# A two-layer sequence model and a mixture block on one core: the half z tile ahead of a step's products, and splits freed tile by tile

**Profile.** How to read it: one execution, slowest core, us unless ns; L and a number is a source line. 1 busy time by engine, 2 the same in 40 slices (tenths; PEclk the granted TensorE clock), 3 DMA queues, 4 the chain that set the end, 5 groups by cost and what they waited for, 6 DMA issues and landing times.

```text
span 3159.1 us, 53191 instructions
## 1 busy us (share of the span) xinstructions
PE 3027.4 (96%) x21120; PEld 2393.2 (76%) x21120; DVE 1342.0 (42%) x2103; ACT 1158.6 (37%) x1576; POOL 1663.1 (53%) x1364
## 2 busy tenths in 40 slices
PE   7889999999899999999998989999999999998997
PEld 5677778878678888888886867777777777776676
DVE  8798962120342221222212045454454454455612
ACT  4355543233442332323323254233233233234521
POOL 4565554444677777777763454344343353444242
PEclk9999999999999999999999999999999999998999
DMA  4566675232222222222221232222222222214522
GB/s 166 163 181 177 197 194 171 93 137 104 80 87 97 86 86 96 86 95 88 86 96 67 93 144 94 88 87 87 88 83 90 88 83 90 88 67 141 167 104 93
DMA packets 126976, 348.13 MB, mean 110 GB/s; under 512 B 59872, under 2 KB 62944, under 8 KB 96240
## 3 DMA queue, kind: packets, MB, share of 16 engines
q1 hardware_dynamic: 126832, 346.00, 33.1%
HBM read 306.33 MB, written 34.90 MB: 108 GB/s over the span
## 4 chain that ended last, share of the span: by engine, by line
PE 71%; issue 10%; POOL 10%; DVE 5%; ACT 3%; DMA 0%; POOLq 0%; SPq 0%; DVEq 0%; ACTq 0%
PE bank L185 21%; PE bank L187 19%; PE bank L186 19%; POOL wlo L167 8%; PE bank L1304 1%; PE bank L1322 1%; PE bank L1975 1%; ACT whi L162 1%; PE bank L1662 1%; PE bank L1673 1%; DVE g L1499 1%; PE bank L2015 1%; PE bank L2049 1%; PE bank L1313 1%; PE bank L1641 0%
## 5 line engine op out<-in xcount | busy, mean ns | idle before, releaser
L167 POOL TENSOR_TENSOR wlo<-wraw,whi 128x512 fp32r<-128x512 f32 (+2 forms) x908 | 1220.4, 1375 | 1256.7 <-ACT whi L162 1256.5
L185 PE MATMUL bank<-rhi,whi 128*128 128x512 f32 x3648 | 1483.0, 407 | 70.4 <-POOL wlo L167 38.5
L186 PE MATMUL bank<-rlo,whi 128*128 128x512 f32 x3648 | 1431.6, 392 | 0.0
L187 PE MATMUL bank<-rhi,wlo 128*128 128x512 f32 x3648 | 1431.4, 392 | 0.0
L185 PEld LDWEIGHTS bank<-rhi,whi 128*128 128x128 f32 x3648 | 690.3, 189 | 256.2 <-issue 63.7
L187 PEld LDWEIGHTS bank<-rhi,wlo 128*128 128x128 f32 x3648 | 690.5, 189 | 147.3
L186 PEld LDWEIGHTS bank<-rlo,whi 128*128 128x128 f32 x3648 | 691.8, 190 | 144.6 <-issue 11.8
L162 ACT ACTIVATE whi<-wraw 128x2048 fp32r<-128x2048 f32 (+2 forms) x230 | 434.0, 1887 | 506.0 <-PE bank L187 347.6
L1104 POOL TENSOR_TENSOR wraw<-wraw,vec 128x512 f32<-128x512 f32 x252 | 256.2, 1048 | 0.0
L928 DVE TENSOR_TENSOR ssum<-ssum,wk 128x512 f32<-128x512 f32 x28 | 20.2, 722 | 294.3 <-ACT wk L918 294.3
L918 ACT ACTIVATE wk<-bank 128x512 f32<-128x512 f32 x32 | 27.9, 872 | 235.9 <-PE bank L187 235.9
(11 more groups left out here) (367 smaller groups left out, 2974.6 us busy)
## 6 DMA issues: line engine op xcount, KB each, us to landing
wraw<-in_wall_dram SPq DMA_DIRECT2D x224, 1024.0 KB, 4.9
g<-in_bmat_dram SPq DMA_DIRECT2D x16, 512.0 KB, 3.9
g<-scr_e SPq DMA_DIRECT2D x128, 64.0 KB, 3.2
scr_a<-ssum SPq DMA_DIRECT2D x24, 256.0 KB, 2.8
g<-in_xp_dram SPq DMA_DIRECT2D x4, 1024.0 KB, 11.7
g<-in_cmat_dram SPq DMA_DIRECT2D x16, 256.0 KB, 7.1
scr_u<-wk SPq DMA_DIRECT2D x16, 256.0 KB, 2.4
scr_y<-wk SPq DMA_DIRECT2D x16, 256.0 KB, 3.2
```

Of the source, the lines that this page charges most:

```text
L167: ins = pool.tensor_tensor(wlo[:, slot, c], wraw[:, slot, c], whi[:, slot, c].bitcast(F32), ALU.subtract)
L185: pe.matmul(out[:, :], whk, rhi[:, k, :], start=(k == first), stop=False)
L186: pe.matmul(out[:, :], whk, rlo[:, k, :], start=False, stop=False)
L187: ins = pe.matmul(out[:, :], wlk, rhi[:, k, :], start=False, stop=(k == last))
```

**Old kernel.**

- median of 3 runs: 3160.45 us (3158.01 to 3162.83)
- the profiled execution: 3160.92 us, span 3159.1 us
- granted TensorE clock, mean: 0.982
- TensorE busy: 3027.4 us (96%)
- VectorE busy: 1342.0 us (42%)
- ScalarE busy: 1158.6 us (37%)
- GpSimd busy: 1663.1 us (53%)
- between 300 and 400 us: TensorE, VectorE: 95.41 us, 91.78 us

**Task.**

```python
def s5_ssm(u, ...):           # 128 groups of 16 channels, 64 complex states each
    # h_t = Abar h_{t-1} + Bbar u_t ;  y_t = Re(C h_t) + D u_t
    ...

def s5_layer(h, ...):
    u, z = jnp.split(rmsnorm(h, g_pre) @ w_in, 2, axis=-1)
    y = jax.nn.gelu(s5_ssm(u, ...))
    y = y * jax.nn.sigmoid(y @ w_glu + b_glu)
    y = y * jax.nn.silu(z)
    return h + rmsnorm(y @ w_out, g_post)

def fox_layer(h, ..., k, v, cum):
    q, z = jnp.split(rmsnorm(h, g_pre) @ w_in, 2, axis=-1)      # 16 heads of 128
    o = fox_attention(q, k, v, cum)                             # causal, softmax
    return h + rmsnorm((o * jax.nn.silu(z)) @ w_out, g_post)

def reference(x, ...):
    return second_block(first_block(x, ...), ...)
```

**Modification.** It moves, in each step, TensorE's half tile of z from behind the output and state products to a place ahead of most of them: behind the first half of the output products, ahead of the first half of the state products and of both second halves. In keeping with it, ScalarE and GpSimd split z's weights earlier in the step, and SyncE issues the step's u, B and E transfers ahead of others. One operand of the output coefficients is first copied to PSUM. The last state powers go from GpSimd to VectorE. Ahead of both output projections, all but the last of the 16 row blocks of activations are split while the tile before is still multiplied, each as soon as its old row block has been read. In the RWKV loop two filler matmuls of weights change places.

```diff
@@ tiles in use
+        ps_c = banks[7][:, 320:320 + GT * SC].rearrange("q (g c) -> q g c", g=GT)
@@ sp_step: u, dk, B and E transfers come ahead of z_store and of the Toeplitz transfers
-                z_store(sp, h + 3)
...
+            if u == 0:
+                z_store(sp, h + 3)
...
@@ dve_out
+            d.tensor_copy(ps_c, cq4[:, 1])
...
-                link(d.tensor_tensor(ta9, over_d(cq4[:, 1, hg], 9), over_c(pij[:, hg], 9), ALU.mult))
+                link(d.tensor_tensor(ta9, over_d(ps_c[:, hg], 9), over_c(pij[:, hg], 9), ALU.mult))
@@ dve_step
+                if lo == 0:
+                    d.wait_ge(e_rdy, E_STEPS - 6)
+                    state_powers(d, link, (4,))
+                    d.sem_inc(e_rdy, 6)
@@ pe_step: behind y_quarters(0), ahead of x_quarters(0)
+            if hi <= 15:
+                project(pe, z_tile(h), 1, range(u * KT // 2, (u + 1) * KT // 2))
             if has_x:
...
                 x_quarters(pe, 1, m["p"], ug[v]).then_inc(x_mm, 1)
-            if hi <= 15:
-                project(pe, z_tile(h), 1, range(u * KT // 2, (u + 1) * KT // 2))
@@ act_step: first in the step
+            if u == 0:
+                act.wait_ge(gemm, z_tile(h) - 1)
+                make_hi(act, z_tile(h), 1, slot_order(1, h + 2))
...
@@ pool_step
+            if u == 0 and lo > 0:
+                make_lo(pool, z_tile(h), 1)
+            if lo >= 1 and hi <= 16:
                 pool.wait_ge(ph_rnd, t + 1)
                 pool.tensor_tensor(m["ph"], m["ph"], sinb[v], ALU.subtract).then_inc(ph_rdy, 1)
-            if u == 0 and lo > 0:
-                make_lo(pool, z_tile(h), 1)
@@ new
+        def project_freeing(pe, n, slot):
+            for k in range(KT):
+                ins = project(pe, n, slot, range(k, k + 1))
+                if k < KT - 1:
+                    ins.then_inc(x_rel, 1)
+
+        def split_hi_freed(act, base, done):
+            for k in range(KT - 1):
+                act.wait_ge(x_rel, base + k + 1)
+                split_hi(act, g2, None, 0, after=(done, 0), ks=range(k, k + 1))
@@ rw_pe
-            fill(14)
+            fill(16)
...
-            fill(8)
+            fill(6)
@@ gpsimd, start
-            state_powers(pool, e_link, (4,))
@@ scalar, ahead of w_out
-            act.wait_ge(gemm, N_WO)
-            split_hi(act, g2, None, 0, after=(glu_m, 0), ks=range(0, 4))
+            split_hi_freed(act, KT - 1, glu_m)
@@ scalar, ahead of fox_w_out
-            act.wait_ge(gemm, N_FO)
-            split_hi(act, g2, None, 0, after=(f_g, 0), ks=range(0, 6))
+            split_hi_freed(act, 2 * KT - 2, f_g)
@@ tensor
-            project(pe, N_FO, 1, range(0, 6), wait_r=64)
+            project(pe, N_FO, 1, range(0, 13), wait_r=64)
             fox_transpose(pe, KT - 1)
-            project(pe, N_FO, 1, range(6, 10), wait_r=64)
+            project(pe, N_FO, 1, range(13, 15), wait_r=64)
             fox_values(pe, KT - 1)
```

More of the change, by code:

```diff
@@ L366, in sp_step @@
                     sp.dma_start(m["et"][s * SC:(s + 1) * SC, :], row.to_broadcast([SC, 1024])).then_inc(be_in, 16)
+            if u == 0:
+                z_store(sp, h + 3)
+            if lo == 17:
+                z_store(sp, 12)
+                w_load_next(sp, N_GLU, 0)
+                z_store(sp, 13)
+            if lo >= 1 and hi <= 16:
+                t = j - 1
+                registers(sp, t, t + 1)
+                sp.wait_ge(k_rdy, t + 1)
+                wait(sp, yq, t)
+                kv = m["kst"][0:SC, :].rearrange("c (g n) -> c g n", g=GT)
+                tv = m["tt"].rearrange("p (g n) -> p g n", g=GT)
+                for s in range(L):
+                    sp.dma_start(tv[s * SC:(s + 1) * SC, :, s * SC:P], kv[:, :, 0:P - s * SC]).then_inc(t_in, 16)
+            if hi <= 15:
                 wait(sp, yq, j - 1)
@@ L445, in dve_step @@
             if lo == 17:
+                z_scale(d, 12, 28, 0)
                 z_scale(d, 13, 29, 1)
@@ L467, in dve_step @@
                 ins.then_inc(p_rdy, 1)
-            if lo == 16:
-                z_scale(d, 12, 28, 0)
             if lo == 0:
@@ L581, in act_step @@
                 ins.then_inc(k_cp, 1)
-            if u == 0:
-                act.wait_ge(gemm, z_tile(h) - 1)
-                make_hi(act, z_tile(h), 1, slot_order(1, h + 2))
             if lo >= 1 and hi <= 16:
@@ L1184, in fox_z, with fox_dve @@
             d.tensor_tensor(mf["zf"], acc[0][:, :], rstd[:, :], ALU.mult).then_inc(evac, 1)
-        def fox_dve(d, link, h):
+        def fox_dve(d, link, h, last=False):
             softmax_max(d, link, h - 1)
@@ L1192, in fox_dve @@
             gate_out(d, h - 1)
+            if last:
+                split_lo(d, g2, None, 64, ks=range(0, KT - 1))
             fox_z(d, h)
@@ L1285, in fox_first, with fox_pe @@
             fox_scores(pe, 0)
-        def fox_pe(pe, h):
+        def fox_pe(pe, h, last=False):
             n = 4 * h + N_FOX
@@ L1294, in fox_pe @@
             fox_turn_v(pe, h)
-            project(pe, n + 3, 0)
+            if last:
+                project_freeing(pe, n + 3, 0)
+            else:
+                project(pe, n + 3, 0)
             fox_scores(pe, h)
@@ L2347, in _ @@
             act_hi(act, 47, 1, 23)
-            act.wait_ge(gemm, N_WO)
-            split_hi(act, g2, None, 0, after=(glu_m, 0), ks=range(0, 4))
+            split_hi_freed(act, KT - 1, glu_m)
             act_glu(act, 47, 1, 23, 15, more=False)
-            split_hi(act, g2, None, 0, after=(glu_m, 0), ks=range(4, KT))
+            split_hi(act, g2, None, 0, after=(glu_m, 0), ks=range(KT - 1, KT))
             tile_pairs(act, 48, 62, lambda act, n, u, h, j: act_out(act, n, u, h, j, V_GPOST0, 16, True))
@@ L2373, in _ @@
             fox_act(act, KT - 1)
-            act.wait_ge(gemm, N_FO)
-            split_hi(act, g2, None, 0, after=(f_g, 0), ks=range(0, 6))
+            split_hi_freed(act, 2 * KT - 2, f_g)
             fox_exp(act, KT - 1)
-            split_hi(act, g2, None, 0, after=(f_g, 0), ks=range(6, 10))
             fox_pt(act, KT - 1)
             fox_silu(act, KT - 1)
-            split_hi(act, g2, None, 0, after=(f_g, 0), ks=range(10, KT))
+            split_hi(act, g2, None, 0, after=(f_g, 0), ks=range(KT - 1, KT))
             act_out(act, N_FO, 1, N_FO // 2, 0, V_GPOST1, 48, False)
@@ L2446, in _ @@
             dve_glu(d, link, 46, 0, 23, 14, 10)
-            split_lo(d, g2, None, 32, ks=range(0, 4))
+            split_lo(d, g2, None, 32, ks=range(0, KT - 1))
             dve_glu(d, link, 47, 1, 23, 15, 11)
-            split_lo(d, g2, None, 32, ks=range(4, KT))
+            split_lo(d, g2, None, 32, ks=range(KT - 1, KT))
             dve_out_squares(d, N_WO, 16)
@@ L2463, in _ @@
             fox_dve(d, link, 1)
-            with d.Fori(2, KT) as h:
+            with d.Fori(2, KT - 1) as h:
                 link.enter(h - 2, 4)
                 fox_dve(d, link, h)
-                link.leave(KT - 2)
+                link.leave(KT - 3)
+            fox_dve(d, link, KT - 1, last=True)
             softmax_max(d, link, KT - 1)
-            split_lo(d, g2, None, 64, ks=range(0, 6))
             softmax_divide(d, link, KT - 1)
-            split_lo(d, g2, None, 64, ks=range(6, 10))
             gate_out(d, KT - 1)
-            split_lo(d, g2, None, 64, ks=range(10, KT))
+            split_lo(d, g2, None, 64, ks=range(KT - 1, KT))
             dve_out_squares(d, N_FO, 48)
@@ L2521, in _ @@
             steps(pe, pe_step)
-            pe_tiles(pe, N_GLU, N_WO, 16)
+            pe_tiles(pe, N_GLU, N_WO - 2, 16)
+            project(pe, N_WO - 2, 0)
+            project_freeing(pe, N_WO - 1, 1)
             pe_tiles(pe, N_WO, N_GATE, 32)
@@ L2528, in _ @@
             fox_pe(pe, 1)
-            with nc.Fori(2, KT, engines=[pe.engine], hint_back_edge=True) as h:
+            with nc.Fori(2, KT - 1, engines=[pe.engine], hint_back_edge=True) as h:
                 fox_pe(pe, h)
-            project(pe, N_FO, 1, range(0, 6), wait_r=64)
+            fox_pe(pe, KT - 1, last=True)
+            project(pe, N_FO, 1, range(0, 13), wait_r=64)
             fox_transpose(pe, KT - 1)
-            project(pe, N_FO, 1, range(6, 10), wait_r=64)
+            project(pe, N_FO, 1, range(13, 15), wait_r=64)
             fox_values(pe, KT - 1)
-            project(pe, N_FO, 1, range(10, KT), wait_r=64)
+            project(pe, N_FO, 1, range(15, KT), wait_r=64)
             project(pe, N_FO + 1, 0)
```

**Predicted.** TensorE was taken to bound the kernel, nearly matched by VectorE in the state-space steps. 3160 us plus 42 lost in the steps minus 11 gained elsewhere gave about 3191; predicted 3190 us, range 3164 to 3208.

**After the run.** The edit cost 1.8% of the run time.

The change makes the kernel slower: 3220.07 us (3218.84 to 3222.26, 4 runs) against 3161.64 us (3158.01 to 3162.99, 4 runs), a ratio of 1.0185 with a 95% interval of 1.0172 to 1.0199, wholly above 1. That is 58 us more, where 30 us more were forecast, and it lies above the forecast range.

A forecast was written before the change was run, and what follows sets the result against it.

The forecast's parts named there:

- one loop in each step: State-space steps: output products end, VectorE writes the next coefficient table (L406), TensorE's next products read it; 6.1 us.
- The steps lose 42 us: State-space steps: the uncovered loop costs about 3 us in each of 14 steps, 42 us lost.
- the full 5.4 us of the half tile: State-space steps: 24 matmuls at 0.226 us that covered the loop; moved, they release the table 5.4 us later.
- the shorter chain and the earlier inputs: State-space steps: PSUM copy 1.0 us and input waits 0.7 us off 5.4; about 3 us if contended VectorE operations run freer.
- The copy to PSUM shortens the chain by about 1 us a step: VectorE's output coefficients in the steps: copying one operand to PSUM should shorten the loop by about 1 us.
- Early weights gain 4 us: State-space steps: weight splits freed from GpSimd's state powers take away 4 of 9.5 us of waits.
- The output projections gain 7 us: Earlier output splits save 5 of 7.3 us of waits ahead of the attention's projection, 2 us ahead of the first layer's.
- The way to the other side: VectorE's chain falls to about 3 us, 3150 us in all: Steps lose nothing if the coefficient chain falls to about 3 us and other waits vanish; 3150 us; chance of faster 0.08.

**Why the prediction had the side and the loop, and missed the clock.**

The main cause is the place of TensorE's half z tile in a state-space step: ahead of the second half of the output products, whose end lets VectorE write the next coefficient table, in place of behind them. With all the rest of the change in place, putting it back alone took the kernel from 3220.07 to 3129.44 us, so it costs 90.6 us. The rest of the change brings 32 us (3161.64 - 3129.44), and 58 us remain. Of the 90.6 us, 56 to 62 us are idle time of TensorE and 28 to 37 us are matmuls at half clock.

- **What bounds the change: one loop in each step.** The prediction said that VectorE may write the next table of output coefficients only after the output products, that the next step of TensorE starts with that table, and that the half tile had covered this loop. This was right. After the change TensorE waits 64.3 us for the table, where it waited 12.5. With the half tile behind the output products but ahead of the second state products the kernel took 3130.07 us, as fast as with the tile at the end. So the release of the table matters, and not the lateness of the second half of the state products.
- **The steps lose 42 us. This is the step that failed.** The term was 3 us in each of 14 steps: it counted the idle time of the uncovered loop, and put the clock that the idle time costs at nothing, without a reason. The steps grew by 65.1 us in the traces, where 38 were forecast (42 lost, 4 won by earlier weights). In each gap of about 4.3 us the granted clock fell from 1.00 to 0.50, that is from 2.4 to 1.2 GHz, and TensorE worked at the lower level for the first 5 us of the next step. With 16 unused matmuls laid into each of 14 gaps the clock stayed at 1.00 (200 to 400 us), and the kernel became 28.5 us faster while doing more work, 3191.59 us. The busy time of TensorE says the same: 3056.8 us in the kernel after, 3019.8 us for the same matmuls with the half tile put back.
- **The idle part of that term was sized well, by two errors that offset each other.** In the kernel with the filled gaps the end of the steps comes 30.0 us sooner (497.2 against 527.2 us), which leaves 35.1 of the 65.1 us, near the 38 forecast. That is luck. The uncovered loop cost 4.4 us a step (61.6 us in 14, from 435.6 with the tile put back to 497.2) and not the full 5.4 us of the half tile (75.6), because with the tile at the end the loop is done 1.4 us before TensorE comes back to it (302.3 against 303.7 us in the trace). And all the rest of the change gave back 26.5 us in the steps (462.1 us before, 435.6 with the tile put back), where the forecast had 33.6 for the shorter chain and the earlier inputs, the 2.4 us a step that brought 5.4 down to 3, and 4 for the weights.
- **The copy to PSUM shortens the chain by about 1 us a step.** The operation fell from 1322 to 761 ns in each of its two uses, so the loop did shorten by 1.1 us; the copy itself takes 0.3 us and stands ahead of the loop (294.0 us in the kernel after, where the loop starts at 301.3). Taken out alone, the copy was worth 8.1 us of the kernel's time, 0.6 us a step.
- **Early weights gain 4 us.** The waits for low weights in the steps fell by more, from 9.5 to 1.8 us. What this alone is worth was not tried.
- **The output projections gain 7 us.** From the end of the steps to the final norm the gain was 3.8 us. The waits for activations went as forecast, from 7.3 to 2.2 us ahead of the attention's projection and from 2.2 us to none ahead of the first layer's. But TensorE then stood longer for weights, 5.2 us where it had stood 2.8, and 3.5 where it had stood 3.2.
- **The way to the other side: VectorE's chain falls to about 3 us, 3150 us in all.** It did not; the chain takes 4.5 us, from 301.3 to 305.8 us. But with only half of the half tile ahead of the output products the kernel took 3143.25 us, faster than before the change: the mean wait was 1.45 us and the mean clock 0.99. So the other side was near in the amount of work that is moved, not in the speed of the chain.

The clock's part could have been read ahead of time as a risk. The Trainium skill, in "TensorE: Matmul & The Clock Gate", section "HAM oscillation — how this bites in real kernels", tells of a kernel whose TensorE is clocked down in the wait of every tile and starts each next one slow, and puts the loss at half of the time spent at half rate. The trace agrees: there are about 5 us of work at 0.50 behind each gap, half of which is 2.5 us, the run with filled gaps measured 2.0 us a step (28.5 / 14), and the busy time of TensorE 2.6 us a step (37.0 / 14).

**What to carry to other kernels.**

Before work is moved ahead of something, look at what that something releases: the half tile was harmless behind the products that free a table (3130 us) and cost 91 us ahead of them. A double buffer does not protect here, since its older half was freed only within the same step; the work that stood between the release and the next use was what hid the writing.

When a gap opens on TensorE in each turn of a loop, price it twice, once as idle time and once as work at half clock behind it, and see in the trace whether the clock falls in it. Here gaps of 4.3 us a step cost 62 us idle and 28 us of clock, and gaps of 1.45 us a step, in which the clock mostly stayed up, cost 14 us in all.

The rest of a change that loses may still be good: with the one move taken back this one was 1.0% faster than before.

**What the runs showed of the hardware.**

- **Unused matmuls can pay.** Sixteen matmuls of 128x512 in each gap, 3.9 us, made the kernel 28.5 us faster, as they kept the granted clock at 1.00 in place of a mean of 0.88 (200 to 430 us).
- **A VectorE operation with both inputs in SBUF and GpSimd slowed each other.** Without the copy to PSUM the two 128x576 multiplies of a step took 1.85 and 0.84 us, 1322 ns in the mean; with one input in PSUM they took 761 ns, both with GpSimd's weight subtractions under way. GpSimd's 128x512 subtractions took 1615 ns in the mean without the copy and 1369 ns with it (200 to 400 us); another of its operations of that shape went the other way between these two kernels, from 1295 to 2228 ns. The Trainium skill, in "SBUF — State Buffer", section "Who interferes with whom", says that a VectorE instruction with two SBUF inputs contends with a GpSimd instruction that reads SBUF. The traces agree in that moving one input away shortened both the multiplies and the subtractions; GpSimd was at work during the 0.84 us use too, so it is not shown here what decides between 0.84 and 1.85 us.

The two multiplies in the kernel without the copy, with GpSimd's subtractions beside them, and then the groups of the subtractions without and with the copy, both with the half tile put back:

```profile
301.48 6.71 POOL L167 TENSOR_TENSOR wlo<-wraw,whi 128x512 fp32r<-128x512 f32 x4 [5.77 <-ACT whi L162]
...
305.20 1.85 DVE L413 TENSOR_TENSOR bank<-g 128x576 f32<-128x576 f32 x1
...
307.98 0.84 DVE L413 TENSOR_TENSOR bank<-g 128x576 f32<-128x576 f32 x1
```

```profile
L167 POOL TENSOR_TENSOR wlo<-wraw,whi 128x512 fp32r<-128x512 f32 x58 | 91.9, 1615 | 75.4 <-ACT whi L162 75.4
```

```profile
L167 POOL TENSOR_TENSOR wlo<-wraw,whi 128x512 fp32r<-128x512 f32 x57 | 76.3, 1369 | 75.1 <-ACT whi L162 75.1
```
